# Attention stage reordered with scores on half the rows, the steps from mix to the first expert reordered, and eleven weight slots

**Profile.** One profiled execution on the slowest core, in us unless ns is written; L12 is line 12 of the kernel. 1 busy time (PEld: TensorE's weight loads), 2 busy tenths in 40 slices (PEclk: granted clock), 3 DMA queues, 4 the chain that ended last, 5 costly groups with the idle time before them and its releaser, 6 DMA issues.

```text
span 1236.8 us, 13207 instructions
## 1 busy us (share of the span) xinstructions
PE 1132.6 (92%) x5377; PEld 525.0 (42%) x5377; DVE 417.3 (34%) x923; ACT 155.0 (13%) x336; POOL 2.4 (0%) x8
## 2 busy tenths in 40 slices
PE   3999999999999999999999999898989898889985
PEld 1588678866333333333333343333333333232322
DVE  3568236516513132331313142231313131313133
ACT  1112123403010101101010110101010101010102
POOL 0000000000000000000000000000000000000000
PEclk9999999998899999999999999999999999999999
DMA  9997941365899999999999999999999999999992
GB/s 341 367 398 308 392 153 69 136 252 228 326 424 430 428 427 428 428 426 429 427 428 428 427 429 426 429 428 427 430 427 428 428 427 428 427 427 430 426 425 119
DMA packets 49054, 465.59 MB, mean 376 GB/s; under 512 B 5466, under 2 KB 6220, under 8 KB 21100
## 3 DMA queue, kind: packets, MB, share of 16 engines
q1 hardware_dynamic: 45592, 461.09, 89.5%
q10 hardware_dynamic: 3412, 3.74, 1.0%
HBM read 463.77 MB, written 1.05 MB: 376 GB/s over the span
## 4 chain that ended last, share of the span: by engine, by line
PE 64%; DMA 27%; DVE 3%; ACT 3%; issue 1%; SPq 0%; ACTq 0%; DVEq 0%
DMA arena<-in_w_gate_up 27%; PE ps L842 20%; PE ps L860 14%; PE ps L599 8%; PE ps L823 5%; PE ps L722 2%; PE ps L744 2%; PE ps L869 2%; PE ps L694 2%; ACT arena L1137 2%; PE ps L831 1%; PE ps L593 1%; ACT arena L1130 1%; PE ps L562 1%; PE ps L877 1%
## 5 line engine op out<-in xcount | busy, mean ns | idle before, releaser
L842 PE MATMUL ps<-arena 128*64 128x512 f32 x2048 | 453.9, 597 | 25.7 <-DMA arena<-in_w_gate_up 25.7
L842 PEld LDWEIGHTS ps<-arena 128*64 128x64 f32 x2048 | 142.2, 137 | 335.3 <-issue 281.9
L860 PE MATMUL ps<-arena 128*64 128x512 f32 x1024 | 229.7, 601 | 11.0 <-ACT arena L1130 11.0
L1510 DVE TENSOR_SCALAR arena<-ps 128x512 f32<-128x512 f32 x32 | 22.1, 692 | 456.0 <-PE ps L842 456.0
L860 PEld LDWEIGHTS ps<-arena 128*64 128x64 f32 x1024 | 71.3, 138 | 147.7 <-issue 132.9
L1126 ACT ACTIVATE arena<-arena 128x512 f32<-128x512 f32 x32 | 20.1, 629 | 747.2 <-DVE arena L1510 747.2
L599 PE MATMUL ps<-arena 128*128 128x256 f32 x448 | 97.7, 379 | 0.0
L599 PEld LDWEIGHTS ps<-arena 128*128 128x128 f32 x448 | 84.9, 190 | 14.0 <-issue 2.5
L1549 DVE TENSOR_TENSOR arena<-ps,arena 64x512 f32<-64x512 f32 x64 | 44.1, 689 | 131.9 <-PE ps L860 131.5
L823 PEld LDWEIGHTS ps<-arena 128*128 128x128 f32 x512 | 58.4, 192 | 13.0 <-issue 13.0
L823 PE MATMUL ps<-arena 128*128 128x128 f32 x512 | 61.4, 278 | 0.0
(11 more groups left out here) (240 smaller groups left out, 616.0 us busy)
## 6 DMA issues: line engine op xcount, KB each, us to landing
arena<-in_w_gate_up SPq DMA_DIRECT2D x128, 2048.0 KB, 36.6
arena<-in_w_down SPq DMA_DIRECT2D x62, 2048.0 KB, 35.8
arena<-in_w_ada SPq DMA_DIRECT2D x12, 2048.0 KB, 17.6
arena<-in_w_in SPq DMA_DIRECT2D x10, 2048.0 KB, 16.4
arena<-in_w_mix_out SPq DMA_DIRECT2D x2, 2048.0 KB, 9.2
arena<-in_w_down SPq DMA_DIRECT2D x4, 1024.0 KB, 21.3
arena<-in_w_hy_out SPq DMA_DIRECT2D x1, 2048.0 KB, 14.9
arena<-in_w_attn_out SPq DMA_DIRECT2D x1, 2048.0 KB, 19.6
```

Source lines behind the costliest of these rows:

```text
L842: last = mm(ps[64 * h:64 * h + 64, 4 + b, :], hTp[:, k, s * 64:(s + 1) * 64], w[:, o:o + 512], start=False, stop=(k == KD - 1))
L860: last = mm(ps[64 * h:64 * h + 64, 6, :], lhs, rows[:, qq * D + h * 512:qq * D + (h + 1) * 512], start=(q == 0), stop=(q == 7))
```

**Starting point.**

| what | value |
|---|---|
| median of three runs | 1241.71 us (1239.51 to 1242.09) |
| profiled execution: its time, its span | 1238.74 us, 1236.8 us |
| PE busy | 1132.6 us (92%) |
| DVE busy | 417.3 us (34%) |
| ACT busy | 155.0 us (13%) |
| HBM read | 463.77 MB, mean 376 GB/s over the span |
| chain of waits by engine | PE 64%, DMA 27%, DVE 3%, ACT 3% |
| first gate_up matmul (L842) | 306.6 us after the start |

**Computes.**

```python
h = rms_norm(x, norm_mix_g) * (1.0 + scale1) + shift1
u = h @ w_in + b_in                       # [hyena x0|x1|v] [q|k|v] [branch gates]
y_hy = hyena_branch(u_hy, ...)            # short conv, long filter, skip, gate
# differential attention: 4 heads, two maps (c) of 64 columns each
s = einsum('bqhcd,bkhcd->bhcqk', q_blk, kf) * scale - slopes * dist
p = softmax(s, axis=-1)
a = p[:, :, 0] - lam * p[:, :, 1]
out = rms_norm(einsum('bhqk,bkhe->bqhe', a, vf), subln_g) * (1.0 - lam_init)
merged = gts[:, :, 0] * (y_hy @ w_hy_out) + gts[:, :, 1] * (y_at @ w_attn_out)
x = x + gate1 * (merged @ w_mix_out)
h = rms_norm(x, norm_ffn_g) * (1.0 + scale2) + shift2
top_val, top_idx = top_k(h @ w_router + b_router, 4)
gates = softmax(top_val)
# expert e, on the rows that chose it:
gu = xb @ w_gate_up[e] + b_gate_up[e]
gate = minimum(gu[:, :1024], 7.0); up = clip(gu[:, 1024:], -7.0, 7.0)
y = ((up + 1.0) * gate * sigmoid(1.702 * gate)) @ w_down[e] + b_down[e]
x = x + gate2 * sum over the four experts of gates * y
out = rms_norm(x, final_norm_g)
```

**Modification.** Attention: queries are kept once (`qT`, no zero-padded copy), and the two maps' scores are taken by matmuls on rows 0 to 63 and 64 to 127, two heads at a time into two PSUM banks. The first scores, logits and difference stand ahead of the Hyena output; the first gate slice stands ahead of the modulation transposes, and the router bias within the loop; the first tile's norm is spread over steps 5 to 7. Mix to gate_up: the residual enters the PSUM sums ahead of the last pair; tokens are gathered from `x1`, and the row norm goes into the selection matrix; ranks are first made for experts 0 and 1 alone; the first gather is in four parts in four banks, scaled by ScalarE and VectorE; counts and expert sums stand between the first gate_up blocks. An eleventh slot covers the regions from `kt` to `ab`. Each pair's selection has two more VectorE instructions, and the norm of one column has three fewer than that of several.

```diff
-        qm = at("qm").rearrange("p (h c t) -> p h c t", h=HEADS, c=2)
+        qT = at("qm", 0, 1024).rearrange("p (h t) -> p h t", h=HEADS)
...
-        slots = [in8, span("dft", 0, 4096), in9, hy, att, span("ur", 4096, 4096), mix0, mix1,
+        slots = [in8, span("dft", 0, 4096), in9, hy, att, span("ur", 4096, 4096), span("kt", 0, 4096), mix0, mix1,
                  span("ur", 0, 4096), span("x", 0, 4096)]
...
             sp.wait_ge(S["pj_sb"], KD)
             down(place(0, DA + 1), 0, 1)
             sp.dma_start(b_down[0:E, :], a["b_down"][0]).then_inc(S["bd_in"], 16)
+            gate_up(place(0, B0), 1, 0)
             wait_used(blocks[-2])
-            gate_up(place(0, B0), 1, 0)
+            gate_up(place(0, B0 + 1), 1, 1)
             wait_used(blocks[-1])
-            gate_up(place(0, B0 + 1), 1, 1)
             gate_up(place(0, B0 + 2), 1, 2)
+            gate_up(place(0, B0 + 3), 1, 3)
             sp.wait_ge(S["x1_rdy"], 5)
             sp.wait_ge(S["bc_sb"], 4)
-            gate_up(place(0, B0 + 3), 1, 3)
+            down(place(0, DB), 1, 0)
...
+            def scores(m):
+                if m:
+                    pe.wait_ge(S["s_sb"], 2 * m)
+                for j in (2 * m, 2 * m + 1):
+                    t, h = j // HEADS, j % HEADS
+                    for c in range(2):
+                        half = slice(64 * c, 64 * c + 64)
+                        last = mm(bank(4 + c, 256, (j % 2) * 256), qT[half, h, t * P:(t + 1) * P], kT[half, h, :],
+                                  start=True, stop=True)
+                    last.then_inc(S["s_ps"], 1)
+
             pe.wait_ge(S["Y_rdy"], 2)
+            pe.wait_ge(S["u_sb"], 10)
+            scores(0)
...
+            pe.wait_ge(S["u_sb"], 14)
             attention_gate(0)
-            pe.wait_ge(S["yhy_rdy"], 1)
+            pe.wait_ge(S["ada1_sb"], 1)
+            ada_cols(1, 1).then_inc(S["mc_ps"], 1)
+            pe.wait_ge(S["ada2_sb"], 2)
+            ada_cols(2, 2).then_inc(S["mc_ps"], 1)
+            pe.wait_ge(S["v_sb"], 2)
             for j in range(2 * HEADS + 1):
                 if j < 2 * HEADS:
                     weights_T(j)
-                    if j + 2 < 2 * HEADS:
-                        scores(j + 2)
+                    if j % 2 == 0 and j + 2 < 2 * HEADS:
+                        scores(j // 2 + 1)
+                if j == 1:
+                    pe.wait_ge(S["yhy_rdy"], 1)
                 if j >= 1:
                     values(j - 1)
+                if j == 1:
+                    router_bias()
                 if j + 1 < KD:
                     attention_gate(j + 1)
...
             pe.wait_ge(S["rb_sb"], 2)
             pe.wait_ge(S["x1T_dve"], 1)
+            router(0, range(4))
+            pe.wait_ge(S["x1_rdy"], 5)
             pe.wait_ge(S["x1T_act"], 1)
-            router(0, range(KD))
-            pe.wait_ge(S["x1_rdy"], 5)
             residual_turned(1, range(4, KD)).then_inc(S["x1T_ps"], 1)
+            router(0, range(4, KD)).then_inc(S["log_ps"], 1)
             pe.wait_ge(S["x1T_dve"], 2)
+            router(1, range(4))
             pe.wait_ge(S["x1T_act"], 2)
-            router(1, range(KD)).then_inc(S["log_ps"], 1)
-
-            for t in range(TT):
-                for h in range(2):
-                    last = mm(bank(2 * t + h), ident, x1[:, t, h * 512:(h + 1) * 512],
-                              start=True, stop=False, skip_group_check=True)
-                last.then_inc(S["res_ps"], 1)
...
+            pe.wait_ge(S["m01_rdy"], 1)
+            ranks(0, M01).then_inc(S["rank_ps"], 1)
...
             pe.wait_ge(S["gub_in"], 32)
...
             pe.wait_ge(S["mask_rdy"], 1)
-            gate_up(0, 0)
+            biases(0)
+            for j in range(NJ):
+                if j % 2:
+                    pe.wait_ge(S["ga0_dve"], j // 2 + 1)
+                else:
+                    pe.wait_ge(S["ga0_act"], j // 2 + 1)
+                gate_up_block(0, 0, j)
+                if j == 0:
+                    counts()
+                elif j == 1:
+                    expert_sums()
...
             for p in range(1, FIXED):
                 pair_of(p)
+            for t in range(TT):
+                for h in range(2):
+                    mm(bank(2 * t + h), ident, x1[:, t, h * 512:(h + 1) * 512],
+                       start=False, stop=False, skip_group_check=True)
...
-            def rows_over_norm(t):
-                act.wait_ge(S["rs_rdy"], 1)
-                act.wait_ge(S["res_ps"], t + 1)
-                A(xn[:, t, :], x1[:, t, :], ACT.Copy, scale=rs[:, t:t + 1]).then_inc(S["xs_rdy"], 1)
...
             logits(0)
-            for j in range(2 * HEADS):
+            logits(1)
+            difference(0)
+
+            v.wait_ge(S["yT_ps"], 1)
+            for c in range(CT):
+                step(V.scalar_tensor_tensor(vT[:, c, :], vT[:, c, :], col(C_DS + c),
+                                            ps[:, 6 + c // 2, (c % 2) * 256:(c % 2) * 256 + 256], ALU.mult, ALU.add))
+            sig(v, V.tensor_tensor(y_hyT, x0T, vT, ALU.mult), "yhy_rdy", 1)
+            ada_columns(1, 1)
+            ada_columns(2, 2)
+
+            turned(0)
+            for j in range(1, 2 * HEADS):
...
+                for t in range(TT):
+                    ins = V.tensor_scalar(Sel[:, t, :], Sel[:, t, :], rs[:, t:t + 1], None, ALU.mult)
...
+            def rstd1(dst, src, n, done=None):
+                m, t = nwt[:, 0:1], nwt[:, 4:5]
+                step(V.tensor_scalar(m, src, -0.5 / n, -0.5 * EPS, ALU.mult, ALU.add))
+                step(V.tensor_scalar(dst.bitcast(I32), m.bitcast(I32), -0.5, float(0x5F3759DF - 1077936128), ALU.mult, ALU.add))
+                for n in range(3):
+                    step(V.scalar_tensor_tensor(t, dst, m, dst, ALU.mult, ALU.mult))
+                    last = V.scalar_tensor_tensor(dst, t, 1.5, dst, ALU.add, ALU.mult)
```

More of the change, by code:

```diff
@@ L116, in build @@
                 ("tab", TABW), ("prm", 128), ("prmT", 128), ("lam", 256), ("bv", 512), ("br", 32),
-                ("cs", 256), ("modc", 48), ("tiny", 890)):
+                ("cs", 256), ("modc", 48), ("tiny", 1040)):
             region(name, words)
@@ L212, in build @@
         nov, exc, inc, tmpe = tiny(32), tiny(48), tiny(32), tiny(32)
-        cntT = at("sc", 384, 128)
+        cntT = at("g1b", 384, 128)
         ef = tiny(ITEMS)
@@ L216, in build @@
         pairs_f = tiny(3)
[L218 to L224, removed]
+        cmpI = at("g1b", 512, 512).rearrange("p (i e) -> p i e", i=EXTRA)
+        pos_k = at("g1b", 0, 256).rearrange("p (k t e) -> p k t e", k=TOPK, t=TT)
+        rank = tiny(64).rearrange("p (t e) -> p t e", t=TT)
+        wrk2 = tiny(64).rearrange("p (t e) -> p t e", t=TT)
+        cntT2 = at("g1b", 256, 128)
+        mrs = tiny(4).rearrange("p (t e) -> p t e", t=TT)
+        M01, rank01 = tiny(4).rearrange("p (t e) -> p t e", t=TT), tiny(4).rearrange("p (t e) -> p t e", t=TT)
+        mixed_gate, squares = tab("dist"), at("kf", 2024, 512)
+        GT = tab("dist")[:, 0:256]
         hTp = at("ht", 0, 1024).rearrange("p (k s) -> p k s", k=KD)
@@ L230, in build @@
         Pw = at("ht", 1792, 256).rearrange("p (t q) -> p t q", t=TT)
-        actT = at("sc", 512, 512).rearrange("p (j s) -> p j s", j=4)
-        act_o = at("sc", 0, 512)
-        u_sb, s_sb, t_sb, g_sb = at("kt", 0, 512), at("kt", 512, 512), at("ve", 0, 512), at("ve", 512, 512)
+        actT = tab("dist").rearrange("p (j s) -> p j s", j=4)
+        u_sb, s_sb, g_sb = at("kf", 2024, 512), at("g1b", 0, 512), at("g1b", 512, 512)
+        t_sb = act_o = u_sb
         mask = at("cs", 0, 128).rearrange("p (i s) -> p i s", i=2)
@@ L253, in build @@
         names = """tab_in x_in prm_in filt_in decay_in dft_in inv_in ada_in lam_in bv_in br_in wr_in gain_in
-            gub_in bd_in fg_in out_done res_ps bd_sb
-            prm_zero qm_zero pad_zero prmT_ps prmT_sb sig_c silu_c
+            gub_in bd_in fg_in out_done bd_sb
+            prm_zero  pad_zero prmT_ps prmT_sb sig_c silu_c
             f1_ps f2_ps f3_ps f4_ps ang_1 ang_2 ang_3 hid_1 hid_2 hid_3 filt_sb
@@ L267, in build @@
         s_front = [sem(f"front_in{j}") for j in range(6)]
-        s_slot = [sem(f"slot_in{k}") for k in range(10)]
+        s_slot = [sem(f"slot_in{k}") for k in range(11)]
         s_last = [sem(f"last_down_in{c}") for c in range(4)]
@@ L454, in expert_of @@
                 return sp.value_load(table_i[0:1, bass.ds(index, 1)], min_val=0, max_val=E - 1)
-            for c in range(NC):
-                free(0, DB + c)
-                down(place(0, DB + c), 1, c)
+            free(0, DB + 1)
+            down(place(0, DB + 1), 1, 1)
             for p in range(1, FIXED):
@@ L636, in _ @@
             last.then_inc(S["yT_ps"], 1)
[L639 to L646, removed]
             def weights_T(j):
@@ L662, in values @@
                 last.then_inc(S["o_ps"], 1)
[L664 to L681, removed]
             def attention_gate(i):
@@ L687, in attention_gate @@
```

(225 more changed lines are left out.)

23 lines of the change are left out of this document (5 added, 18 removed).

**After the run.** Faster: a run takes 0.54% less time than it did.

The changed kernel took 1233.21 us (median of five runs, 1230.67 to 1235.13) against 1239.51 us for the kernel before (1237.48 to 1242.09; five runs; the 1241.71 us above is the median of three of them). The ratio is 0.9946, with a 95% interval of 0.9928 to 0.9965: faster, by about 7 us, where 18 us had been forecast. The profiled executions have spans of 1228.9 us (after) and 1236.8 us (before).

What follows compares the result with a forecast made beforehand. The prediction took the kernel as bound by the weight stream from 345 to 1209 us. Attention's 8 us, mix to gate_up's 5 us and the eleventh slot's 4.9 us sum to 18 us, giving 1224 us, range 1215 to 1234 us.

Steps and rivals of the forecast that it cites:

- the slot's term: Weight loads: an eleventh slot is filled in idle stream time, worth 4.9 us.
- the experts are bound by the weight stream: From 345 to 1209 us: DMA engines full at 427 GB/s, PE busy for 804 of 864 us.
- time won ahead of the first gate_up is won for the end: Before the continuous stream: the end moves with when it becomes continuous and the blocks loaded by then; 18 us in all.
- The 46% and 60%: Around the first gate_up: shares for which the stream was said to idle, slots being full until PE consumes a block.
- Attention, taken as 8 us: Attention: reordering fills two PE idles of 2.1 us, side-by-side half-row scores save about 3.5 us, other waits about a microsecond.
- Mix to gate_up, taken as 5 us: Mix to gate_up: residual matmuls (5.4 us) and ScalarE's scaling (1.5 us) go; partly overlapped with top-4, so 5 us, not 7.
- the clock as its rival: Gather and first pair: PE at the lower clock loses some 36 us, about 1260 us; chance of slower 0.04.

**Why the forecast of 18 us was wrong: the time won before gate_up was given back behind it.**

**The main cause.** The change moved the counts and expert sums from ahead of the first gate_up to in between its blocks. VectorE needs the sums for its chain of positions, gates and tables, at whose end it scales the down biases. Before the change that chain ended at 316.6 us, 5.6 us ahead of the end of gate_up. After it the chain started at 308.0 us and ended at 319.0 us, 4 us behind the end of gate_up. TensorE stood for 3.8 us, then did the down biases in 6.46 us in place of 3.70 us. So the first down product started at 327.3 us, 0.7 us earlier than before, although gate_up had started 8.0 us earlier. These 0.7 us and about 6 us from the eleventh slot make up the 7 us measured. With the counts put back ahead of gate_up, and the sums behind its first block, the kernel took 1224.4 us in place of 1233.2 us, and the wait was gone from the trace. The measured 1233.2 us lies just within the forecast range of 1215 to 1234 us, but that doesn't speak for the reasoning, of which only the slot's term came through to the time.

**That the experts are bound by the weight stream: right.** From 345 us to the last gate_up landing the stream ran at 427 GB/s, and PE was busy for 800 of 853 us. The residual placed ahead of the last pair and the two added instructions in each selection cost nothing that shows there.

**That time won ahead of the first gate_up is won for the end: the step that failed.** The forecast let the end move with the moment at which the stream becomes continuous, and counted what attention and the steps behind the mix win as won for that moment. But the four blocks of the first gate_up free four slots, and four loads of 4.9 us make 19.6 us of stream. After the change the first block was consumed at 302.2 us, so by an estimate from these numbers the four loads end near 322 us. The next slots come free only in the down product that starts at 327.3 us. The trace shows it: DMA shares of 0.53 and 0.37 in the two stretches of 8 us from 320 us, 8.8 us of idle stream, where before the change these stretches had 1.01 and 0.78. The time to carry through was that of the first down product, and I followed the chain only to the gate_up. Four kernels with eleven slots show it side by side: the changed one, and the same with unread matmuls added, with the counts put back, and with both. Their first down products start at 327.3, 324.1, 322.3 and 317.7 us, and their spans are 1228.9, 1226.7, 1224.6 and 1220.6 us, in the same order. The starts of their first gate_up (298.6, 295.4, 302.1 and 297.1 us) are not in that order. The 46% and 60% that the forecast read as the stream's idle shares around the first gate_up are its busy shares; no term of the sum used them.

**Attention, taken as 8 us: right in kind, 6.6 us by the trace.** PE's idle time at its start is gone. The half-row scores took 1.06 us for two steps in place of 1.74, which saves 2.7 us in eight steps, not the 3.5 us forecast. The Trainium skill's page "TensorEngine Tiling (Array Packing)", section "Theoretical Speedup", gives up to two times for contractions of 64 rows; the trace has 1.6 times. Of the waits for VectorE near the end of the stage one of 1.1 us stayed. The parts that the forecast named add up to 8.7 us, not 8.

**Mix to gate_up, taken as 5 us: 1.4 us.** From the transposes behind the mix to the first gate_up it was 25.0 us before and 23.6 us after. The gather began 10.0 us earlier, of which attention is 6.6, but took 6.8 us in place of 3.8. With the residual's matmuls gone, PE waited for 2.6 us on the top-4, and the granted clock was 0.50 from 288 to 296 us, which is the lower level of 1.2 GHz. Before the change the clock was low there too (0.60), but the residual's matmuls ran in that time, and the gather behind them found the clock at 1.00. With matmuls that nobody reads put into the waits, the clock stayed at 1.00 and the gather took 3.85 us. The Trainium skill's page "TensorE: Matmul & The Clock Gate", section "What's actually happening", says that the gate sets the clock by how busy the engine has been recently; this pair of traces agrees. The forecast had named the clock as its rival and priced it at 36 us for the first two experts; that didn't come true. The first gate_up ran at 1.00; only the steps from the top-4 to the gather and, behind the wait for VectorE, the down biases ran at the lower level, and so did the first matmuls of the down product, as they had before the change. The clock was the smaller part of the loss: with the clock mended alone the kernel still took 1229.6 us and waited for the same 3.8 us. With the clock and the counts mended it took 1222.0 us, near the forecast of 1224 us.

**The eleventh slot, taken as 4.9 us: held, as the only term that reached the time.** With ten slots in the changed kernel the time was 1239.2 us, a ratio to before of 0.9996 (0.9984 to 1.0008), so the slot is worth about 6 us, uncertain by some 3 us, and the rest of the change nothing that can be measured. The slot without the rest was not measured. The order of the steps as it stands returned attention's gain in full.

**What to carry to other kernels.**

Where a stream of loads is released by consumption, follow an earlier start to the next release behind it, here past gate_up to the first down product, before it is counted as a gain. Work moved off the path to a first matmul may feed a long chain on another engine: look up when that chain ended before, and how much room it had. And what is taken off TensorE ahead of a dense stage may have been what gave that stage its full clock, so price the stage behind it at both levels.

**What the runs showed of the hardware.**

Between router and gather TensorE has narrow matmuls and waits of 0.8 to 2.6 us for VectorE. In the changed kernel the granted clock was 0.50 from 288 to 296 us, and 32 gather matmuls of 128 columns took 6.80 us. With five matmuls whose result nobody reads put into these waits, the clock stayed at 1.00, the same gather took 3.85 us, and the kernel wasn't slower for the added work. Which wait lowers the clock isn't shown: with the counts put back ahead of gate_up it fell among 24 router matmuls (4.07 us in place of 2.62 us), behind a wait of 0.8 us and ahead of the longer one.

A wait of 3.8 us ahead of the down biases was followed by a second such fall (0.50 from 320 to 328 us). In the three traces with this wait (the changed kernel, the same with unread matmuls, and with ten slots) the eight matmuls of the down biases took 6.46, 6.47 and 6.97 us, and in the three without it 3.70 us: the wait cost another 2.8 us or more in the matmuls behind it.
